# Hymba encoder layer: the convolution branch of the routing stage runs three steps ahead of the output projection instead of six

### What is the reference?

```python
hc = layer_norm(hc, ln_g, ln_b)          # over 512 channels, after the depthwise convolution
conv = jax.nn.silu(hc)
h = h + jnp.concatenate([attn, conv], axis=-1) @ w_out[l]        # w_out is 1024 x 1024
hn = rms_norm(h, norm2_g[l])
logits = hn @ router_w + router_b                                # 32 experts
top_val, top_idx = lax.top_k(logits, TOP_K)                      # 4 of 32
gates = jax.nn.softmax(top_val, axis=-1)
...
h = h + moe(hn, ...)                     # clamped SwiGLU of the chosen experts, in a later stage
```

### What does the change do?

Every task behind the convolution's own moves forward by three steps (projection 6 to 3, residual 7 to 4, ranks 8 to 5, the last tasks 9 to 6). Inside the convolution the root moves from lag 3 to 2, its scaling from 3 to 2, the sigmoid and the shift from 4 to 2, the swish from 5 to 3, the variance from 2 to 1. The order inside a step changes with it on ScalarE and VectorE. The root now waits for the centring of the next tile. w_out is split in steps one to three.

```diff
--- before.py
+++ after.py
@@ -1060,7 +1060,7 @@
         x = a["x"][0]
         w_attn = a["w_out"][0, 0:ATTN].rearrange("(g i d) n -> g i d n", g=N_KV, d=HEAD)
         w_conv = a["w_out"][0, ATTN:].rearrange("(c p) n -> c p n", p=P)
-        W_STEPS = [[], [0], [1, 2], [3, 4], [5, 6], [7]]
+        W_STEPS = [[], [0, 1], [2, 3, 4], [5, 6, 7]]
 
         b_low = slice(2 * EXPERTS, 3 * EXPERTS)
         b_raw = x_t[0]
@@ -1107,7 +1107,7 @@
                     sp.wait_ge(h2b_ready, t + 1)
                     sp.dma_start(k.out[0, ds(t * P, P), :], h2b[par][:, :]).then_inc(h2b_stored[par], 16)
 
-                pipeline(sp, TILES, [(9, store_h2), (7, store_hn), (5, load)])
+                pipeline(sp, TILES, [(6, store_h2), (4, store_hn), (2, load)])
                 for s in range(2):
                     sp.wait_ge(hn_stored[s], 16 * (TILES // 2))
                     sp.wait_ge(h2b_stored[s], 16 * (TILES // 2))
@@ -1144,7 +1144,7 @@
                     ins.then_inc(shifted, 1)
 
                 pool.wait_ge(ln_loaded, 32)
-                unrolled(pool, TILES, [(4, shift_rows), (9, scatter), (0, weight_low)])
+                unrolled(pool, TILES, [(0, weight_low), (2, shift_rows), (6, scatter)])
                 for s in range(2):
                     pool.wait_ge(scattered[s], 16 * TOP * (TILES // 2))
 
@@ -1200,9 +1200,9 @@
                     act.wait_ge(var_ready, t + 1)
 
                     if isinstance(t, int):
-                        act.wait_ge(mean_ready, min(t + 3, TILES))
+                        act.wait_ge(centred, min(t + 2, TILES))
                     else:
-                        act.wait_ge(mean_ready, t + 3)
+                        act.wait_ge(centred, t + 2)
                     wait(act, scaled, t - 1)
                     nc.scalar.activation(deviation[par][:, :], mv_ps[:, P:2 * P], ACT.Sqrt, scale=1.0 / CONV,
                                          bias=k.eps[:, 1:2]).then_inc(deviation_ready, 1)
@@ -1212,7 +1212,7 @@
                     wait(act, swished, t - 1)
                     if isinstance(t, int) and t == 0:
                         act.wait_ge(ln_loaded, 32)
-                    for c in range(CC):
+                    for c in reversed(range(CC)):
                         ins = nc.scalar.activation(sig[par][:, c, :], z(t, c), ACT.Sigmoid, scale=gain[:, c:c + 1],
                                                    bias=shift[:, c:c + 1])
                     ins.then_inc(sigmoid_ready, 1)
@@ -1223,8 +1223,9 @@
                             act.wait_ge(w_loaded[kk], 32 if kk < GROUP else 16)
                             nc.scalar.activation(w_high[:, kk, :], w_raw[kk][:, :], ACT.Copy).then_inc(w_high_ready, 1)
 
-                pipeline(act, TILES, [(9, copy_gates), (3, root_conv), (8, copy_turned), (6, split_high), (7, square),
-                                      (8, exponentials), (1, square_conv), (4, sigmoid_conv), (0, weight_high)])
+                pipeline(act, TILES, [(3, split_high), (6, copy_gates), (5, copy_turned), (2, root_conv),
+                                      (1, square_conv), (2, sigmoid_conv), (4, square), (5, exponentials),
+                                      (0, weight_high)])
 
             @block.tensor
             def _(pe):
@@ -1303,16 +1304,14 @@
 
                 def variance(t, par, m):
                     pe.wait_ge(squared, t + 1)
-
-                    pe.wait_ge(centred, min(t + 2, TILES))
                     wait(pe, deviation_ready, t)
                     for c in range(CC):
                         mm = nc.tensor.matmul(mv_ps[:, P:2 * P], ones[:, :], side[par][:, c, :], start=c == 0,
                                               stop=c == CC - 1)
                     mm.then_inc(var_ready, 1)
 
-                unrolled(pe, TILES, [(6, project_left), (8, ranks), (7, turn), (8, biases), (2, variance), (0, mean),
-                                     (6, project_right), (7, router)])
+                unrolled(pe, TILES, [(3, project_left), (5, ranks), (4, turn), (5, biases), (1, variance), (0, mean),
+                                     (3, project_right), (4, router)])
 
             @block.vector
             def _(dve):
@@ -1450,8 +1449,8 @@
                         nc.vector.tensor_tensor(b_parts[b_low, :], b_raw[b_low, :], b_parts[b_low, :].bitcast(F32),
                                                 ALU.subtract).then_inc(bias_split, 1)
 
-                pipeline(dve, TILES, [(9, put_rows), (9, add_biases), (6, split_low), (7, residual), (1, centre),
-                                      (8, pick_top), (7, norm_rows), (8, weigh_top), (3, scale_conv), (5, swish),
+                pipeline(dve, TILES, [(3, swish), (3, split_low), (6, put_rows), (6, add_biases), (1, centre),
+                                      (2, scale_conv), (4, residual), (5, pick_top), (4, norm_rows), (5, weigh_top),
                                       (0, weight_parts)])
 
 
```

### What did one profiled run look like?

The page is one execution under the profiler, slowest core; times in us unless marked ns, Lnnn a source line. Parts: engine busy times, 40 slices in busy tenths (PEclk is TensorE's granted clock), DMA queues, the critical chain, the costliest instruction groups (busy, mean ns, idle before and its releaser), DMA issues.

```text
span 3576.7 us, 61949 instructions
## 1 busy us (share of the span) xinstructions
PE 3454.9 (97%) x22274; PEld 3074.9 (86%) x22274; DVE 2291.2 (64%) x3068; ACT 1571.2 (44%) x2240; POOL 843.5 (24%) x817
## 2 busy tenths in 40 slices
PE   8999989979948999999999999999999999999998
PEld 6777766668838999999999999999999999999997
DVE  2299988657755555555556666665666676676775
ACT  2222246656623334333444444444444454454454
POOL 0000033223422222222222233212222222322222
PEclk9999999979968999999999999999999999999999
DMA  3000000032224555555565666667667667667666
GB/s 114 24 18 24 1 25 0 1 101 95 101 77 162 165 157 165 160 159 176 171 181 177 182 193 192 198 209 213 207 204 231 213 215 236 216 214 237 214 216 194
DMA packets 385382, 539.80 MB, mean 151 GB/s; under 512 B 22386, under 2 KB 288627, under 8 KB 385236
## 3 DMA queue, kind: packets, MB, share of 16 engines
q1 hardware_dynamic: 356516, 454.56, 38.8%
q0 software_dynamic: 25712, 82.50, 10.1%
q10 hardware_dynamic: 3040, 1.14, 0.2%
HBM read 478.74 MB, written 59.38 MB: 150 GB/s over the span
## 4 chain that ended last, share of the span: by engine, by line
PE 69%; DMA 0%; issue 0%; DVE 0%; ACTq 0%; ACT 0%; POOLq 0%
PE experts_gu_ps L1893 15%; PE experts_gu_ps L1892 15%; PE experts_gu_ps L1894 15%; PE experts_dn_ps L1908 8%; PE experts_dn_ps L1906 8%; PE experts_dn_ps L1907 8%; PE experts_xt_ps L1871 2%; DMA experts_index<-slot_list 0%; DMA experts_xs<-hn_rows,experts_index 0%; DVE experts_wl L1940 0%; ACTq L1695 0%; DVE experts_xl L1948 0%; ACT experts_xh L1813 0%; POOLq L1608 0%; POOLq L1738 0%
## 5 line engine op out<-in xcount | busy, mean ns | idle before, releaser
L1892 PE MATMUL experts_gu_ps<-experts_xh,experts_wh 128*128 128x256 f32 (+12 forms) x4096 | 1185.7, 289 | 4.0 <-issue 2.4
L1893 PE MATMUL experts_gu_ps<-experts_xl,experts_wh 128*128 128x256 f32 (+12 forms) x4096 | 1186.2, 290 | 0.0
L1894 PE MATMUL experts_gu_ps<-experts_xh,experts_wl 128*128 128x256 f32 (+12 forms) x4096 | 1185.5, 289 | 0.2 <-issue 0.2
L1940 DVE TENSOR_TENSOR experts_wl<-experts_raw,experts_wh 128x2048 fp32r<-128x2048 f32 x388 | 1012.8, 2618 | 195.8 <-ACT experts_wh L1807 195.8
L1892 PEld LDWEIGHTS experts_gu_ps<-experts_xh,experts_wh 128*128 128x128 f32 x4096 | 779.7, 190 | 6.0 <-issue 4.8
L1893 PEld LDWEIGHTS experts_gu_ps<-experts_xl,experts_wh 128*128 128x128 f32 x4096 | 780.2, 190 | 1.2
L1894 PEld LDWEIGHTS experts_gu_ps<-experts_xh,experts_wl 128*128 128x128 f32 x4096 | 779.6, 190 | 0.5 <-issue 0.5
L1807 ACT ACTIVATE experts_wh<-experts_raw 128x2048 fp32r<-128x2048 f32 x388 | 740.4, 1908 | 12.6 <-DMA experts_raw<-in_w_gate_up 11.6
L1974 DVE TENSOR_SCALAR experts_g_act<-experts_gu_ps,bias_gu 128x256 f32<-128x256 f32 (+1 forms) x256 | 137.9, 538 | 632.6 <-PE experts_gu_ps L1894 632.6
L1836 ACT ACTIVATE experts_sg<-experts_g_act 128x256 f32<-128x256 f32 (+1 forms) x256 | 118.3, 462 | 858.9 <-DVE experts_g_act L1974 858.9
L1906 PE MATMUL experts_dn_ps<-experts_wh,experts_ah 128*128 128x512 f32 x1232 | 491.4, 399 | 0.0
(11 more groups left out here) (250 smaller groups left out, 3780.7 us busy)
## 6 DMA issues: line engine op xcount, KB each, us to landing
experts_raw<-in_w_gate_up SPq DMA_DIRECT2D x520, 512.0 KB, 4.4
experts_raw<-in_w_down SPq DMA_DIRECT2D x256, 512.0 KB, 4.7
project_x_rows<-in_x SPq DMA_DIRECT2D x16, 512.0 KB, 3.6
route_x_t<-in_x SPq DMA_DIRECT2D x16, 512.0 KB, 4.1
hn_rows<-route_hn SPq DMA_DIRECT2D x16, 512.0 KB, 2.8
out<-route_h2b SPq DMA_DIRECT2D x16, 512.0 KB, 2.6
project_w_in<-in_w_in SPq DMA_DIRECT2D x8, 896.0 KB, 9.4
hn_rows<-attend_zeros SPq DMA_DIRECT2D x3, 512.0 KB
```

The costliest lines, as they stand in the source:

```text
L1892: nc.tensor.matmul(o, h[:, kk, at], xh[:, kk, 0:width], start=kk == 0, stop=False)
L1893: nc.tensor.matmul(o, h[:, kk, at], xl[:, kk, 0:width], start=False, stop=False)
L1894: mm = nc.tensor.matmul(o, lo[:, kk, at], xh[:, kk, 0:width], start=False, stop=kk == KD - 1)
L1940: nc.vector.tensor_tensor(wl[c % 3][:, ks, :], raw[(2 * c + part) % 3][:, :, :], wh[c % 3][:, ks, :].bitcast(F32), ALU.subtract) \
```

### What were the times without the change?

| what | value |
|---|---|
| time, median of three runs | 3575.34 us |
| the profiled execution's own time, and its span | 3579.77 us, 3576.7 us |
| TensorE busy over the whole span | 3454.9 us (97%) |
| first and last matmul of the output projection (L1237) start | 756.8 us, 1010.1 us |
| first and last residual (VectorE, L1339) start | 772.6 us, 1011.0 us |
| granted TensorE clock, 728 to 736 us and 776 to 784 us | 0.50, 1.00 |
| TensorE busy in each 8 us from 776 to 968 us | 8.00 us |
| VectorE busy in 880 to 888 and in 888 to 896 us | 4.75 us, 7.16 us |
| one step in the middle: residuals at 886.71 and 903.16 us | 16.45 us apart |
| in that step, TensorE: ranks (L1279), biases (L1293), mean (L1301), right half (L1237) start | 893.67, 894.95, 896.39, 897.21 us |
| in that step, VectorE: exponentials taken up (L1374), gate parts end (L1384) | 891.73 us, 893.44 us |
| in that step, ScalarE: exponentials (L1185) end | 891.16 us |

### Did it help?

The edit cost 0.87% of the run time.

The changed kernel takes 3606.41 us (median, 3604.24 to 3609.18) against 3575.41 us for the kernel before beside it: 31.0 us slower, ratio 1.0087, 95% interval 1.0076 to 1.0099. The forecast was 3618 us with a range of 3596 to 3636.

A forecast was written before the change was run, and what follows sets the result against it. TensorE, never resting, sets the 16.45 us step; before that, splitting w_out bounds the start. Some 12 steps 3.2 us longer (38), 4 for moved matmuls and 1 at the start make 43 us slower: 3618 us, range 3596 to 3636.

The forecast's parts named there:

- Direction and place: Whole kernel: 43 us slower, nearly all in the routing steps, growing from 16.45 to about 19.6 us; slower: 0.89.
- The main cause: ScalarE, each step: sigmoid ahead of the square, and a fourth table load of 1.28 us; exponentials end 3.0 us later.
- The late ranks: TensorE's ranks, each step: about 2.4 us late, as exponentials end 3.0 us later and had 0.55 us of slack.
- the wait for the sigmoid: ScalarE, each step: the square starts 2.9 us after the residual's start instead of 1.26.
- The late biases: ScalarE's gates' copy behind the split, which waits for the swish: delays TensorE's biases by some 0.8 us a step.
- VectorE's wait: VectorE, each step: waits for the root between centring and scaling, so nothing is won back.
- The short lead as such: Rival tested in the experiments: the short lead of three steps itself makes the step longer; no chance given.
- Matmuls moved out of the start: TensorE: three means and two variances, about 0.85 us each, move into its full steps: 4 us more.
- The start: Before the first projection: w_out must still be split and one tile normalised; projection near 758 us, 1 us later.
- The clock: TensorE: idling in every step, it may be granted its lower clock; a further risk upward, no size given.

### Why was the prediction right, and where its sizes were off?

**Direction and place: right.** The forecast was that the start of the stage gains almost nothing and every step of the routing loop gets longer, 43 us in all. Measured were 31.0 us, with the first projection at 755.3 us instead of 756.8, and neighbouring steps of 18.98 and 18.72 us instead of 16.45. By TensorE's starts, the last residual comes 28.6 us later: 12.4 us because the ranks start later behind the left half, about 12 because the biases start later behind the ranks, 4.2 for matmuls moved into the full steps, 1.6 for one stretch of 3.4 us at the lower clock, less 1.5 at the start.

**The main cause: right, and shown.** The forecast named ScalarE: the sigmoid of the convolution stands ahead of the square of the residual, so the square waits for it, and because the sigmoid's table is then in place, the root behind the square needs a table load of its own. That extra load of 1.28 us in every step is the largest single cause of the loss. With it alone left out, by another function in the root's place, the changed kernel took 3586.3 us instead of 3606.4, 20.1 of the 31.0 us, and the time from first to last residual fell by 16.7 us with 13 loads fewer in it (some 1.6 us of this is the lower clock, which that kernel didn't meet). The order itself is shown by two kernels that differ only in the place of the sigmoid (both with one step more of lead than the change): 3603.4 us with it ahead of the square, 3581.1 us with it last, 22.3 us, of which about 8 were paid through three falls of the granted clock. The Trainium skill, "ScalarE: Activation LUTs", section "What ACT_TABLE_LOAD costs", gives about 1283 ns for the load and a drain of about 1380 ns on top. The trace agrees on the load, 1.28 us, but not on the drain: the root starts 0.02 us behind its load (881.18 + 1.28 us, then 882.48), and leaving the load out gave back 1.15 to 1.26 us in a middle step. So 1.28 us is the price here.

**The late ranks: mechanism right, mis-sized.** The ranks are TensorE's matmuls that wait for VectorE's gates, and these wait for ScalarE's exponentials. They were put at 2.4 us late in every step, 29 us over 12 steps. Measured against 6.96 us from residual to ranks before, they were 8.85 and 7.90 us in turn: 1.9 and 0.9 us late, and 12.4 us in all. The term that was too large is the wait for the sigmoid, put at 1.6 us in every step. With the extra table load left out and the sigmoid still ahead of the square, the ranks came 7.6 and 7.1 us after the residual, only 0.6 and 0.1 us late. The missed point is that two neighbouring steps differ. In every second step the load for the convolution's root runs before the centring is done (load at 890.11 us, root at 892.50), so the scaling ends 1.8 us before the residual starts (894.58 against 896.38), the square starts 1.25 us after the residual's start as it did before the change, and only the extra load is in the way. The late ranks alone were put 16 us too high, more than the 12 us by which the whole forecast was; the biases and the clock took part of it back. The step was said to grow by 3.2 us and grew by 2.4.

**The late biases: right in size where the ranks were late most.** ScalarE's copy of the gates stands behind its split of the mixed rows, which waits for the swish; that was put at 0.8 us. From ranks to biases it was 2.08 and 2.58 us instead of 1.28, so 0.8 and 1.3, and about 12 us in all instead of 10. As a cause it doesn't stand alone: with the copy put first again the kernel took 3603.7 us, 2.7 less, because VectorE's list ends at the same time (in every second step it waits 1.76 us for the root between centring and scaling, and the residual comes right behind).

**VectorE's wait: right that nothing is won back, but small by itself.** The forecast had VectorE wait for the convolution's root between centring and scaling. With the sigmoid last and the gates' copy first (and one step more of lead than in the change) the kernel took 3580.1 us. In its middle one step was then 17.16 us, with the residual right behind the scaling, and the next 16.4 us, but for one of 18.00 us at the lower clock.

**The short lead as such: not the main cause.** With one step more between the convolution and the projection, and nothing else, the kernel took 3603.4 us, 3 less than the change. Its trace lost about 8 us to the lower clock, so without that it might be some 9 us.

**Matmuls moved out of the start: right.** Three means and two variances in full steps were put at 4 us; by their starts they are 4.2 us.

**The start: right as a number, wrong as a reason.** It was put at 1 us later, since w_out must be split anyway; it came 1.5 us earlier. The kernel before with only the new steps of w_out began projecting at 763.1 us and took 3581.0 us, so the packing of the split costs 6.2 us, and the rest of the change, with its three steps fewer, said to bring little, brings 7.7 us. Two larger terms cancel, and that the number came out near was luck.

**The clock: the risk was named, and is seen once.** TensorE's granted clock was 1.00 between 776 and 968 us before; after, one slice of 8 us shows 0.79 (the lower level, 1.2 GHz, for about 3.4 us of it), and its step takes 20.6 us, 1.6 us or so more than its neighbours.

### What carries over to other kernels?

In a software pipeline a lag says how early a task may run, but its place in the engine's list says what it holds up: before a task moves ahead of another in the same step, look at what it waits for, and whether that comes later than what the other waits for. Count the table loads of a step on ScalarE in the new order, since a function moved between two that shared a table adds a load: here 54 between first and last residual instead of 41. And when two engines' lists end a step together, lifting the wait of one shows almost nothing (2.7 us here); read who waits for whom after the edit.

### What was not expected of the hardware?

In the start after the change, VectorE's low part of one block of w_out took 3.30 us where the same instruction took 1.22 us before. GpSimd worked on another block beside it in both kernels; what differs is which of the two began first. Before, VectorE began first, and GpSimd's subtraction was the long one:

```profile
736.64 1.22 DVE L1444 TENSOR_TENSOR w_low<-route_h2b,w_high 128x1024 fp32r<-128x1024 f32 x1
```

```profile
736.81 3.26 POOL L1136 TENSOR_TENSOR w_low<-route_hn,w_high 128x1024 fp32r<-128x1024 f32 x1 [7.65 <-DVE w_high L1441]
```

After, GpSimd began first:

```profile
735.97 3.30 DVE L1443 TENSOR_TENSOR w_low<-route_h2b,w_high 128x1024 fp32r<-128x1024 f32 x1 [0.20 <-ACT w_high L1224]
```

```profile
735.85 2.34 POOL L1136 TENSOR_TENSOR w_low<-route_hn,w_high 128x1024 fp32r<-128x1024 f32 x1 [6.21 <-DVE w_high L1440]
```

In both, the second to begin ends about its own usual time (1.22 us on VectorE, 2.34 us on GpSimd) after the first has ended: 737.86 + 2.34 is 740.20, seen 740.07; 738.19 + 1.22 is 739.41, seen 739.27. The Trainium skill, "GPSIMD Engine Reference", section "Key points", says that GpSimd shares its SBUF interfaces with VectorE, with contention for VectorE instructions with two SBUF inputs; the trace agrees, and shows GpSimd held up as well as VectorE.

And TensorE's granted clock fell in some full steps and not in neighbours with the same waits. After the change it went to the lower level (0.50) at about 964.1 us; before that TensorE had waited 1.74 us ahead of the ranks at 961.65 us and 0.46 us ahead of the biases at 963.74. In the step at 886.25 us waits of 1.74 and 0.45 us left it at 1.00. With one step more of lead and the same order it was 0.61, 0.79 and 0.83 in three slices of 8 us, where three steps took 20.4 to 22.2 us instead of about 18.4. With both orders put back and one step more of lead it fell at about 888.2 us, for some 3.4 us, after a wait of 0.56 us, and in that run TensorE's longest wait in the full steps was 0.6 us. Why it falls in these steps and not in their neighbours stays open; no run here tells it.
